# Level masks on the half product in a chunked WKV7 recurrence; additions become copies; turns and key products move inside the levels

## The chip, the cores and the metric
One core of a Trainium2 chip. The metric is the device time of one execution of the whole program in microseconds (us), the median of several executions.

## The reference
The program is two transformer blocks over 512 tokens of width 1024, the second with 256 context tokens beside them. The second block has, as one of its mixers, RWKV-7 with 8 heads of 64 in two directions. Only its scan bears on this case. For each head and token, with a 64x64 state S:

```
sa = S @ a_t
S  = S * w_t + outer(sa, b_t) + outer(v_t, k_t)
y  = S @ r_t
```

Here `a` is minus the normed key, `b` the normed key times a rate, `k` the scaled key and `w` the decay. The context tokens go first and the 512 tokens follow, 768 in all; the backward direction goes through them in reverse. The outputs of both directions are added up.

## The kernel before
The scan is the stage `Wkv` (from L2029). It takes 64 tokens at a time for 8 heads and 2 directions at once, so 16 problems of 64x64, and there are 12 such steps (`STEPS`), of which TensorE runs 11 in a loop and the last one unrolled. The tokens within a chunk depend on one another through a triangular matrix, `lt`; the stage inverts I + `lt` by doubling: blocks of 2 are known (`first_low`), and five levels (`LEVELS`) join blocks of 2, 4, 8, 16 and 32 into blocks of twice the size. The inverse is held as `x` and turned as `xt`.

A level has these parts, each a group of 32 matmuls of 64x64 on TensorE (`step`, L2203):

- `half(lv)`: the part of `lt` that this level joins, `lo`, times `x`, into banks 6 and 7 (L2211). ScalarE copies it to `t1` (L2373).
- `grow(lv)`: `xt` and `t1` into banks 4 and 5 (L2224), added to `x` by VectorE (L2468). There is none in the last level.
- `grow_turned(lv)`: `t1` and `xt` into bank 3 (L2232), added to `xt` by VectorE (L2471).

GpSimd (POOL in the views) makes `lo` for each level, `lt` times the mask `joins` of the level, one or two levels ahead (L2556).

All engines run their own queue in the order of the code and meet at semaphores. Ahead of level 0 TensorE turns three tiles of the step, `vc`, `bt` and `kt`, into banks 6, 7 and 0 (L2184, four transposes each), ScalarE copies them out (L2369), and then come the key products `key_grams` (L2169). `gram(2)` (L2161) stands in level 0, `w_from_state` (L2250) in level 1, the two halves of `w_from_keys` (L2274) in levels 2 and 3, `y_from_state` (L2258) in level 4. After the levels come `first_grams` of the next step (L2161 twice), the product with the inverse (L2307), the turned gram (L2178), and the outputs and state (L2266, L2317, L2321, L2325). Matmuls of the same names that stand in several places are told apart by their place in time.

ScalarE makes the exponentials of the next step in levels 0 and 1 (`decays`, `growths`) and its scaled keys (`scaled`, four activations, L2360) in level 2, and copies `wv` in level 3 (L2382). VectorE has `removal` and `replacement` of the next step in levels 1 to 3, and after the levels, in this order: `reading` (L2412), `low` (mask of `lt`, L2420, and predicated copy to `x`, L2427), `new_keys` (L2402), `up` (predicated copy to `xt`, L2433), `state` (L2439), `outputs` (L2452), `decayed` (L2445). POOL presets `x` and `xt` with the unit matrix (L2518) and makes `kt` in `more_factors` (L2535), the key sums in `key_totals` and `bt` and `vc` in `keyed`.

TensorE's waits in the loop compare a semaphore with a register, which is then raised (`wait`, L2192).

Of the kernel before, what the change touches and what calls it, by code (L numbers as in the profile page):

```python
# [2028 lines left out]
class Wkv(Stage):  # L2029
# [7 lines left out]
    def __init__(self, k, w, y, ksum):  # L2037
# [4 lines left out]
        for name, per in (("exps", 1), ("keyed", 1), ("read", 1), ("keys_scaled", 1), ("new_keys", 1), ("factors", 1), ("more_factors", 1),  # L2042
                          ("key_totals", 1), ("grams", 3), ("tokens", 3), ("token_rows", 3), ("more_grams", 1), ("last_grams", 1),
                          ("presets", 2), ("masked", 3), ("more_masked", 2), ("level_blocks", self.LEVELS),
                          ("level_half", self.LEVELS), ("level_half_copied", self.LEVELS), ("level_summed", sums),
                          ("level_added", sums), ("w_summed", 4), ("w_copied", 1), ("u_summed", 1), ("u_copied", 1),
# [3 lines left out]
    TURNS = {"factors": (1,), "more_factors": (0,), "y_added": (-1,), "masked": (2, 4), "read": (0,), "token_rows": (1, 2),  # L2050
             "level_blocks": tuple(range(5)), "level_half_copied": tuple(range(5)), "level_added": tuple(range(9)),
# [71 lines left out]
    def key_grams(self, i):  # L2123

        return self.kern.psum[:, 2:4, :].rearrange("p e (b k t) -> p b e k t", b=4, k=2)[:, :, :, i, :]
# [5 lines left out]
    @staticmethod  # L2131
    def four(x):
        return x.rearrange("p (b e t) -> p b e t", b=4, e=2)

# [8 lines left out]
    def tensor(self, pe):  # L2143
# [21 lines left out]
        def key_grams():  # L2165
            for c in range(4):
                for e, d in corners:
                    at = c // 2 * 256 + self.home(c, d) * P
                    last = t.matmul(psum[64 * d:64 * d + 64, 2 + e, at:at + P], self.by_dim(w.kt, c, d, e),  # L2169
                                    self.both(w.ar, c, d, e), start=True, stop=True)  # L2170
            return last
# [31 lines left out]
        def step(n, more):  # L2203
            def half(lv):
                if lv:
                    wait("level_added", n, self.sum_of(lv - 1, 0))
                else:
                    wait("token_rows", n, 1)
                wait("level_blocks", n, lv)
                for c, e, d in units:  # L2210
                    last = t.matmul(bank_of(6, d, c, e, self.home(c, d)), self.plain(w.lo[lv % 2], c, e, d), self.plain(w.x, c, e, d),  # L2211
# [3 lines left out]
            def ready(lv):  # L2215
                wait("level_half_copied", n, lv)
                if lv:
                    wait("level_added", n, self.sum_of(lv - 1, 1))
# [3 lines left out]
            def grow(lv):  # L2222
                for c, e, d in units:
                    last = t.matmul(bank_of(4, self.home(c, d), c, e, d), self.turned(w.xt, c, e, d), self.turned(w.t1, c, e, d),  # L2224
# [3 lines left out]
            def grow_turned(lv):  # L2228
                if lv == 0:
                    wait("more_masked", n, 0)  # L2230
                for c, e, d in units:
                    last = t.matmul(self.turned(psum[:, 3, :], c, e, d), self.turned(w.t1, c, e, d), self.turned(w.xt, c, e, d),  # L2232
# [45 lines left out]
            wait("more_factors", n)  # L2278
            turn(6, w.vc)
            turn(7, w.bt)  # L2280
            wait("y_added", n, -1)
            turn(0, w.kt)
            wait("masked", n, 2)
            wait("read", n)
            key_grams().then_inc(self.sem("more_grams"), 1)
            for lv in range(self.LEVELS):
                half(lv)
                if lv == 0:
                    wait("token_rows", n, 2)
# [12 lines left out]
                grow_turned(lv)  # L2302
            if more:
                first_grams(n, 1)
            wait("level_added", n, self.sum_of(last_lv, 1))
# [34 lines left out]
    def scalar(self, act):  # L2340
# [1835 lines left out]
```

## Time and profile before

| | |
|---|---|
| median of 3 runs | 2863.74 us (2863.36 to 2864.04) |
| the profiled execution | 2863.22 us |
| its span | 2861.4 us |
| mean granted TensorE clock over the span | 0.93 |
| TensorE matmul busy over the span | 2508.4 us (88%) |
| VectorE, ScalarE, POOL busy over the span | 1637.7 us, 1215.2 us, 426.4 us |
| the stage of the scan | about 1352 to 1644 us |

The profile shows one execution. Busy time is the time in which at least one instruction of an engine ran. Matmuls overlap one another, so a group of 32 is shown with a time longer than the distance to the next group. In a timeline a bracket at a line's end is the idle time of the engine ahead of it and what ended it; "issue" there is idle time that no wait in the profile explains, and a q behind an engine's name is that engine's sequencer.

### The profile page before, as it was taken

Reading aid. Unit: us, or ns where it says so; the run is one execution under the profiler, and the core shown is the slowest. Engines: PE = TensorE matmul, PEld = TensorE weight load, DVE = VectorE, ACT = ScalarE, POOL = GpSimd, SP = SyncE. Lnnn points to the kernel's source line nnn. Section 1 sums busy time; section 2 is a strip of 40 time slices with the busy share of each in tenths; the row PEclk is TensorE's granted clock in tenths of the full one; section 3 lists DMA queues with packets and bytes.
Section 4 is the critical chain, followed back from the end, with each engine's and each line's share of the span. In section 5 each row is a group of like instructions: output and inputs, shape, how many; then the busy total and the mean of one; then the engine's idle time right before and its main releaser. Section 6 shows DMA issues by size and latency. Waiting matters only on the chain.

```text
span 2861.4 us, 55427 instructions
## 1 busy us (share of the span) xinstructions
PE 2508.4 (88%) x23264; PEld 1945.2 (68%) x23264; DVE 1637.7 (57%) x2360; ACT 1215.2 (42%) x1740; POOL 426.4 (15%) x412
## 2 busy tenths in 40 slices
PE   6979889999978779997888887899977889988996
PEld 5745577787857436785888765777766656767774
DVE  3655535555442274445566564588965355548895
ACT  2433333222231216424333324278864247446784
POOL 1010001000010020002455401122220030012221
PEclk9978989999999779998999988999988899999997
DMA  4246922222211000100000031199863100017995
GB/s 176 89 154 254 351 87 96 96 88 97 93 61 45 25 0 1 78 16 5 2 0 0 10 139 61 68 385 378 339 263 133 66 1 2 25 70 286 355 345 199
DMA packets 63892, 353.33 MB, mean 123 GB/s; under 512 B 15329, under 2 KB 15345, under 8 KB 27248
## 3 DMA queue, kind: packets, MB, share of 16 engines
q1 hardware_dynamic: 41792, 292.60, 26.9%
q0 software_dynamic: 21936, 58.50, 5.5%
q8 instruction: 109, 1.79, 0.2%
q14 instruction: 55, 0.45, 0.0%
HBM read 344.91 MB, written 36.70 MB: 133 GB/s over the span
## 4 chain that ended last, share of the span: by engine, by line
PE 72%; DVE 8%; ACT 5%; issue 4%; PEld 3%; DVEq 3%; DMA 2%; POOL 1%; POOLq 1%; ACTq 1%; PEldq 1%
PE psum L642 13%; PE psum L436 12%; PE psum L3271 9%; PE psum L3293 4%; PE psum L1187 4%; PE psum L1827 3%; PE psum L1206 3%; PE psum L1197 3%; PE psum L2882 2%; PEld psum L436 2%; PE psum L2232 2%; PE psum L1733 2%; PE psum L2211 1%; PE psum L3236 1%; PE psum L1045 1%
## 5 line engine op out<-in xcount | busy, mean ns | idle before, releaser
L436 PE MATMUL psum<-arena_r 128*128 128x512 f32 (+1 forms) x976 | 312.3, 361 | 4.3 <-DVE weight_slots_r L462 4.2
L642 PE MATMUL psum<-arena_r 128*128 128x512 f32 x704 | 250.8, 397 | 10.8 <-issue 4.0
L436 PE MATMUL psum<-arena_r,weight_slots_r 128*128 128x512 f32 (+1 forms) x696 | 249.1, 358 | 0.0
L457 ACT ACTIVATE arena_r<-weight_slots 128x1024 fp32r<-128x1024 f32 x73 | 76.4, 1057 | 334.5 <-PE psum L436 251.1
L642 PE MATMUL psum<-arena_r,weight_slots_r 128*128 128x512 f32 x528 | 209.1, 396 | 0.0
L436 PEld LDWEIGHTS psum<-arena_r 128*128 128x128 f32 x976 | 179.3, 190 | 36.0 <-issue 4.3
L436 PE MATMUL psum<-h_t_r,arena_r 128*128 128x512 f32 (+1 forms) x528 | 192.7, 365 | 0.0
L3225 DVE TENSOR_TENSOR weight_slots_r<-weight_slots,arena_r 128x2048 fp32r<-128x2048 f32 x78 | 177.6, 2290 | 20.1 <-ACT arena_r L3220 19.7
L3225 DVE TENSOR_TENSOR weight_slots_r<-weight_slots,h_t_r 128x2048 fp32r<-128x2048 f32 x72 | 163.9, 2290 | 20.9 <-ACT h_t_r L3220 20.8
L642 PEld LDWEIGHTS psum<-arena_r 128*128 128x128 f32 x704 | 133.8, 190 | 45.6 <-issue 13.6
L1271 DVE TENSOR_REDUCE stat<-psum 128x1 f32<-128x768 f32 (+1 forms) x112 | 98.7, 881 | 108.1 <-PE psum L1187 107.9
L3271 PE MATMUL psum<-weight_slots_r,arena_r 128*128 128x512 f32 x400 | 157.7, 394 | 0.0
L3220 ACT ACTIVATE arena_r<-weight_slots 128x2048 fp32r<-128x2048 f32 x78 | 148.2, 1919 | 17.4 <-DMA weight_slots<-in_weights 16.7
L436 PEld LDWEIGHTS psum<-arena_r,weight_slots_r 128*128 128x128 f32 x696 | 131.7, 189 | 20.3
L3220 ACT ACTIVATE h_t_r<-weight_slots 128x2048 fp32r<-128x2048 f32 x72 | 136.8, 1920 | 17.4 <-DMA weight_slots<-in_weights 16.9
L3271 PE MATMUL psum<-arena_r 128*128 128x512 f32 x416 | 132.2, 399 | 10.1 <-issue 7.5
L642 PE MATMUL psum<-h_t_r,arena_r 128*128 128x512 f32 x352 | 140.3, 399 | 0.0
L1187 PE MATMUL psum<-arena 64*128 64x384 f32 (+2 forms) x416 | 121.0, 532 | 8.6 <-POOL arena L1237 4.9
L3271 PE MATMUL psum<-h_t_r,arena_r 128*128 128x512 f32 x384 | 122.5, 400 | 5.7 <-issue 5.7
L642 PEld LDWEIGHTS psum<-arena_r,weight_slots_r 128*128 128x128 f32 x528 | 100.2, 190 | 22.6
L462 DVE TENSOR_TENSOR weight_slots_r<-weight_slots,arena_r 128x1024 fp32r<-128x1024 f32 x73 | 88.4, 1219 | 45.2 <-ACT arena_r L457 44.3
L3379 POOL DMA_INDIRECT arena<-h_rows,arena x50 | 71.7, 1435 | 274.1 <-PE psum L3236 190.0
(469 smaller groups left out, 5485.0 us busy)
## 6 DMA issues: line engine op xcount, KB each, us to landing
weight_slots<-in_weights SPq DMA_DIRECT2D x277, 1024.0 KB, 6.8
arena<-y_rows POOLq DMA_DIRECT2D x20, 512.0 KB, 7.9
h_rows<-arena POOLq DMA_DIRECT2D x10, 512.0 KB, 2.9
x_keep<-x_t POOLq DMA_DIRECT2D x1, 3072.0 KB, 9.0
x_t<-x_keep POOLq DMA_DIRECT2D x2, 1536.0 KB, 8.6
x_t<-in_x POOLq DMA_DIRECT2D x1, 2048.0 KB, 9.8
out_x<-x_t SPq DMA_DIRECT2D x1, 2048.0 KB, 7.2
arena<-in_toe POOLq DMA_DIRECT2D x1, 1792.0 KB, 7.3
```

The source lines that it names most:

```text
L436: last = self.nc.tensor.matmul(self.bank(n), w[:, kt, :], self.operand(part, kt, a, b), start=(i == 0), stop=(i == len(passes) - 1))
L462: self.nc.vector.tensor_tensor(out=self.tile_weights(self.kern.slots_r, t), in0=self.tile_weights(self.kern.slots, t), in1=self.w_hi[:, t ...
L642: last = nc.tensor.matmul(bank, w(p, k), x(q, k), start=(k == j == 0), stop=(k == n - 1 and j == 2))
L1187: last = t_.matmul(s[:, r, a:b], q, key[:, a:b], start=True, stop=True)
L1197: last = t_.transpose(self.turned_bank(u)[:, i * P:(i + 1) * P], self.probs[:, u % 2, i * P:(i + 1) * P], kern.ident)
L1206: last = t_.matmul(self.out_bank()[64 * e:64 * e + 64, :], self.units[u][2](i), self.probs_t[:, u % 4, i * P:(i + 1) * P], start=(i == 0), ...
L1271: v.reduce_max(kern.row_max[:, par], self.score_bank(u), mybir.AxisListType.XY)
L1827: last = self.nc.tensor.matmul(self.bank(n), w, x, start=(i == 0), stop=(i == len(pairs) - 1))
L3220: self.nc.scalar.activation(self.weights(item)[0], x, ACT.Copy).then_inc(self.rounded[0], 1)
L3225: self.nc.vector.tensor_tensor(out=self.kern.slots_r[:, slot, :], in0=self.kern.slots[:, slot, :], in1=hi.bitcast(F32), op=ALU.subtract).t ...
L3271: last = nc.tensor.matmul(ps[t % 2], x[:, t % 2, kt * P:(kt + 1) * P], w[:, k, :], start=(kt == 0 and i == 0), stop=(kt == KT - 1 and i == 2))
L3293: last = nc.tensor.matmul(ps[5 + half], x[:, t % 2, k * P:(k + 1) * P], w[:, k, half * 512:(half + 1) * 512], start=(k == 0 and i == 0), s ...
```

## The change
The reading and masking within a level changes sides, and much of what stood ahead of the levels goes inside them:

- `lt` keeps a unit diagonal (POOL writes it once, VectorE fills the strict part by a predicated copy). `half` multiplies the whole `lt` with `x`; VectorE then multiplies the result with a mask of the level, which holds the unit matrix too, as it writes `t1` (`joined`). `grow` and `grow_turned` so give the new `x` and `xt` in full, and ScalarE copies them in place of the additions. POOL's five multiplications a step are gone.
- The turns go through bank 2, one at a time: `bt` in level 0, `vc` in level 1, `kt` in level 2. ScalarE copies each after its copies of that level. The key products go to banks 0 and 1 and stand in level 0; `gram(2)` goes to level 1, both halves of `w_from_keys` to level 3.
- On VectorE the masks of the key products stand in level 0, that of `gram(2)` in level 1, `new_keys` of the next step in level 2, `removal` and `replacement` in level 3; after the levels `low` and `up` come first, `reading` after them.
- On POOL `key_totals` and `keyed` start the step.

```diff
-            wait("more_factors", n)
-            turn(6, w.vc)
-            turn(7, w.bt)
-            wait("y_added", n, -1)
-            turn(0, w.kt)
-            wait("masked", n, 2)
-            wait("read", n)
-            key_grams().then_inc(self.sem("more_grams"), 1)
             for lv in range(self.LEVELS):
                 half(lv)
                 if lv == 0:
-                    wait("token_rows", n, 2)
+                    wait("masked", n, 2)
+                    turn(2, w.bt)
+                    wait("more_factors", n)
+                    wait("read", n)
+                    wait("y_added", n, -1)
+                    key_grams().then_inc(self.sem("more_grams"), 1)
+                if lv == 1:
+                    wait("more_masked", n, 0)
                     gram(2).then_inc(self.sem("last_grams"), 1)
-                if lv == 1:
+                    wait("token_rows", n, 0)
+                    turn(2, w.vc)
+                if lv == 2:
                     w_from_state()
-                if lv == 2:
+                    wait("token_rows", n, 1)
+                    turn(2, w.kt)
+                if lv == 3:
                     w_from_keys(0)
-                if lv == 3:
                     w_from_keys(1)
                 if lv == last_lv:
                     y_from_state()
...
+            wait("token_rows", n, 2)
             if more:
                 first_grams(n, 1)
...
         def step(n):
-            for i, (bank, x) in enumerate(((6, w.vr), (7, w.br), (0, w.kr))):
-                act.wait_ge(*self.at("tokens", n, i))
-                s.activation(x, psum[:, bank, :], ACT.Copy).then_inc(self.sem("token_rows"), 1)
             more = n + 1 < self.STEPS
             for lv in range(self.LEVELS):
-                act.wait_ge(*self.at("level_half", n, lv))
-                s.activation(self.two(w.t1), self.by_rows(6), ACT.Copy).then_inc(self.sem("level_half_copied"), 1)
+                if lv < self.LEVELS - 1:
+                    act.wait_ge(*self.at("level_summed", n, self.sum_of(lv, 0)))
+                    s.activation(self.two(w.x), self.by_rows(4), ACT.Copy).then_inc(self.sem("level_grown"), 1)
+                act.wait_ge(*self.at("level_summed", n, self.sum_of(lv, 1)))
+                s.activation(w.xt, psum[:, 3, :], ACT.Copy).then_inc(self.sem("level_grown"), 1)
+                if lv < 3:
+                    act.wait_ge(*self.at("tokens", n, lv))
+                    s.activation((w.br, w.vr, w.kr)[lv], psum[:, 2, :], ACT.Copy).then_inc(self.sem("token_rows"), 1)
...
+        def joined(n, lv):
+            m = w.joins[:, lv * CHUNK:(lv + 1) * CHUNK].rearrange("p (d b t) -> p d b t", d=1, b=1).broadcast_to([P, 2, 4, CHUNK])
+            dve.wait_ge(*self.at("level_half", n, lv))
+            v.tensor_tensor(out=self.squares(w.t1), in0=self.squares_of(6), in1=m, op=ALU.mult).then_inc(
+                self.sem("level_half_masked"), 1)
...
             more = n + 1 < self.STEPS
-            dve.wait_ge(*self.at("more_grams", n))
-            for i, (dst, m) in enumerate(((w.lkt, w.strict), (w.rkt, w.incl))):
-                v.tensor_tensor(out=self.four(dst), in0=self.key_grams(i), in1=spread(m), op=ALU.mult)
-            dve.drain().then_inc(self.sem("more_masked"), 1)
             for lv in range(self.LEVELS):
+                joined(n, lv)
                 if lv == 0:
+                    dve.wait_ge(*self.at("more_grams", n))
+                    for i, (dst, m) in enumerate(((w.lkt, w.strict), (w.rkt, w.incl))):
+                        v.tensor_tensor(out=self.four(dst), in0=self.key_grams(i), in1=spread(m), op=ALU.mult)
+                    dve.drain().then_inc(self.sem("more_masked"), 1)
+                if lv == 1:
                     dve.wait_ge(*self.at("last_grams", n))
                     mask(2, w.rbt, w.incl).then_inc(self.sem("more_masked"), 1)
-                if lv < self.LEVELS - 1:
-                    dve.wait_ge(*self.at("level_summed", n, self.sum_of(lv, 0)))
-                    v.tensor_tensor(out=self.two(w.x), in0=self.two(w.x), in1=self.by_rows(4), op=ALU.add).then_inc(
-                        self.sem("level_added"), 1)
-                dve.wait_ge(*self.at("level_summed", n, self.sum_of(lv, 1)))
-                v.tensor_tensor(out=w.xt, in0=w.xt, in1=psum[:, 3, :], op=ALU.add).then_inc(self.sem("level_added"), 1)
-                if lv in (1, 2) and more:
-                    if lv == 1:
-                        dve.wait_ge(*self.at("exps", n + 1))
-                        dve.wait_ge(*self.at("w_summed", n, 0))
-                    removal(n + 1, lv - 1)
+                if lv == 2 and more:
+                    new_keys(n + 1)
+                if lv == 3 and more:
+                    dve.wait_ge(*self.at("exps", n + 1))
+                    dve.wait_ge(*self.at("w_summed", n, 0))
+                    removal(n + 1, 0)
+                    removal(n + 1, 1)
                 if lv == 3 and more:
                     replacement(n + 1)
             if more:
+                low(n + 1)
+                up(n + 1)
                 dve.wait_ge(*self.at("w_summed", n, 3))
                 reading(n + 1, 0)
                 reading(n + 1, 1)
                 dve.drain().then_inc(self.sem("read"), 1)
-                low(n + 1)
-                new_keys(n + 1)
-                up(n + 1)
             state(n)
             outputs(n)
             decayed(n)
...
         for n in range(self.STEPS):
-            for lv in range(self.LEVELS):
-                m = w.joins[:, lv * CHUNK:(lv + 1) * CHUNK].rearrange("p (a t) -> p a t", a=1).broadcast_to([P, 8, CHUNK])
-                if lv == 0:
-                    pool.wait_ge(*self.at("masked", n, 0))
-                elif lv >= 2:
-                    pool.wait_ge(*self.at("level_half", n, lv - 2))
-                g_.tensor_tensor(out=w.lo[lv % 2].rearrange("p (a t) -> p a t", a=8), in0=w.lt.rearrange("p (a t) -> p a t", a=8),
-                                 in1=m, op=ALU.mult).then_inc(self.sem("level_blocks"), 1)
-                if lv == 1:
-                    key_totals(n)
-                if lv == 2 and n + 1 < self.STEPS:
-                    keyed(n + 1)
+            key_totals(n)
+            if n + 1 < self.STEPS:
+                keyed(n + 1)
```

ScalarE's other work stays where it was: `decays` behind the copies of level 0, `growths` behind those of level 1, `scaled` behind those of level 2, the copy of `wv` behind those of level 3.

## Rows read from the trace of the kernel before
**Rows 1.** Busy time by engine over the stage; then granted clock and DMA.
```profile
1350.00:1640.00 290.00, 248.68 (x10484) 231.15 (x10487) 179.06 (x308) 97.74 (x190) 155.20 (x164) 0.97 0.00 1
```
**Rows 2.** Timeline of TensorE, one steady step: start, duration, engine, line, count.
```profile
1456.69 1.55 PE L2184 MATMUL psum<-consts,arena 128*128 128x128 f32 x12 [0.51 <-POOLq L2536]
1458.17 1.10 PE L2169 MATMUL psum<-rstd,arena 64*64 64x128 f32 x32
1459.10 0.64 PE L2211 MATMUL psum<-arena 64*64 64x64 f32 x32
...
1460.63 0.69 PE L2224 MATMUL psum<-arena 64*64 64x64 f32 x32 [0.42 <-ACT arena L2373]
1461.12 1.13 PE L2232 MATMUL psum<-arena 64*64 64x64 f32 x32
1462.30 0.69 PE L2211 MATMUL psum<-arena 64*64 64x64 f32 x32
...
1473.61 1.09 PE L2232 MATMUL psum<-arena 64*64 64x64 f32 x30
...
1474.56 0.63 PE L2161 MATMUL psum<-rstd,arena 64*64 64x64 f32 x29
...
1475.01 0.68 PE L2161 MATMUL psum<-arena,rstd 64*64 64x64 f32 x31
...
1477.81 0.69 PE L2317 MATMUL psum<-arena 64*64 64x64 f32 x32 [0.55 <-DVE arena L2427]
...
1483.88 0.69 PE L2224 MATMUL psum<-arena 64*64 64x64 f32 x32 [0.42 <-ACT arena L2373]
```
**Rows 3.** Timeline of ScalarE in the same step.
```profile
1457.36 1.57 ACT L2369 ACTIVATE arena<-psum 128x512 f32<-128x512 f32 x3 [3.64 <-PE psum L2184]
...
1463.06 0.60 ACT L2373 ACTIVATE arena<-psum 128x512 f32<-128x512 f32 x1 [2.13 <-PE psum L2211]
...
1466.79 1.64 ACT L2360 ACTIVATE arena<-weight_slots,x_t 128x128 f32<-128x128 f32 x4
```
**Rows 4.** Timeline of VectorE in the same step.
```profile
1462.30 0.69 DVE L2471 TENSOR_TENSOR arena<-arena,psum 128x512 f32<-128x512 f32 x1 [0.23 <-PE psum L2232]
...
1476.36 0.69 DVE L2420 TENSOR_TENSOR arena<-psum,x_t 128x512 f32<-128x512 f32 x1 [0.19 <-issue]
1476.97 0.71 DVE L2427 COPY_PREDICATED arena<-x_t,psum 128x512 f32<-128x512 int32 x1
1477.58 0.74 DVE L2402 TENSOR_TENSOR arena<-arena 128x256 f32<-128x256 f32 x2
1478.51 0.75 DVE L2433 COPY_PREDICATED arena<-x_t,psum 128x512 f32<-128x512 int32 x1 [0.19 <-issue]
1479.16 0.66 DVE L2439 TENSOR_TENSOR arena<-arena,psum 128x512 f32<-128x512 f32 x1
1479.75 0.91 DVE L2452 TENSOR_TENSOR h_t<-h_t,psum 128x256 f32<-128x256 f32 x2
1480.83 0.94 DVE L2445 TENSOR_TENSOR arena<-arena 128x512 f32<-128x512 f32 x1 [0.17 <-issue]
```
**Rows 5.** Timeline on entry: ScalarE, then the VectorE operation that its drain releases.
```profile
1349.04 0.61 ACT L2353 ACTIVATE arena<-weight_slots 128x512 f32<-128x512 f32 x1
...
1349.81 0.43 DVE L2407 SCALAR_TENSOR_TENSOR rstd<-x_t,arena 128x256 f32<-128x256 f32 x1 [2.72 <-ACTq L2354]
```
**Rows 6.** Timeline of POOL in the steady step, and VectorE in the last step.
```profile
1476.41 0.61 POOL L2518 COPY arena<-x_t 128x512 f32<-128x512 f32 x1 [2.62 <-PE psum L2307]
...
1479.94 2.95 POOL L2556 TENSOR_TENSOR arena<-arena,x_t 128x512 f32<-128x512 f32 x2 [0.18 <-issue]
...
1643.31 0.69 DVE L2445 TENSOR_TENSOR arena<-arena 128x512 f32<-128x512 f32 x1 [0.17 <-issue]
```
**Rows 7.** First step: TensorE's timeline, then busy times and granted clock just after.
```profile
1383.03 0.63 PE L2266 MATMUL psum<-arena 64*64 64x64 f32 x27 [1.89 <-issue]
...
1384.00:1386.00 2.00, 2.00 (x77) 1.88 (x66) 0.69 (x1) 0.00 (x0) 2.00 (x2) 0.50 0.03 8
```

More of the change, by code:

```diff
@@ L2133, in four, with half_of, squares, squares_of @@
         return x.rearrange("p (b e t) -> p b e t", b=4, e=2)
+    @staticmethod
+    def half_of(x, c, e, d):
+        r, at = 64 * Wkv.home(c, d), d * 256 + c // 2 * P + e * 64
+        return x[r:r + 64, at:at + 64]
+    @staticmethod
+    def squares(x):
+        return x.rearrange("p (d b t) -> p d b t", d=2, b=4)
+    def squares_of(self, first):
+        return self.kern.psum[:, first:first + 2, 0:256].rearrange("p d (b t) -> p d b t", b=4)
     def by_rows(self, first):
@@ L2205, in half @@
                 if lv:
[L2206 to L2209, printed above, removed]
+                    wait("level_grown", n, self.sum_of(lv - 1, 0))
                 for c, e, d in units:
-                    last = t.matmul(bank_of(6, d, c, e, self.home(c, d)), self.plain(w.lo[lv % 2], c, e, d), self.plain(w.x, c, e, d),
+                    last = t.matmul(bank_of(6, d, c, e, self.home(c, d)), self.plain(w.lt, c, e, d), self.plain(w.x, c, e, d),
                                     start=True, stop=True)
@@ L2223, in grow @@
                 for c, e, d in units:
-                    last = t.matmul(bank_of(4, self.home(c, d), c, e, d), self.turned(w.xt, c, e, d), self.turned(w.t1, c, e, d),
+                    last = t.matmul(bank_of(4, self.home(c, d), c, e, d), self.turned(w.xt, c, e, d), self.half_of(w.t1, c, e, d),
                                     start=True, stop=True)
@@ L2228, in grow_turned @@
             def grow_turned(lv):
-                if lv == 0:
-                    wait("more_masked", n, 0)
                 for c, e, d in units:
-                    last = t.matmul(self.turned(psum[:, 3, :], c, e, d), self.turned(w.t1, c, e, d), self.turned(w.xt, c, e, d),
+                    last = t.matmul(self.turned(psum[:, 3, :], c, e, d), self.half_of(w.t1, c, e, d), self.turned(w.xt, c, e, d),
                                     start=True, stop=True)
@@ L2424, in low @@
             dve.wait_ge(*self.at("grams", n, 1))
-            mask(0, w.lt, w.strict).then_inc(self.sem("masked"), 1)
             dve.wait_ge(*self.at("presets", n, 0))
+            v.copy_predicated(out=self.four(w.lt), mask=spread(w.strict.bitcast(I32)),
+                              data=self.by_head(*self.GRAMS[0])).then_inc(self.sem("masked"), 1)
             v.copy_predicated(out=self.four(w.x), mask=spread(w.first_low.bitcast(I32)),
@@ L2507, in keyed @@
             if n:
-                pool.wait_ge(*self.at("last_grams", n - 1))
+                pool.wait_ge(*self.at("tokens", n - 1, 1))
             for d in (0, 1):
@@ L2543, in key_totals @@
             pool.drain().then_inc(self.sem("key_totals"), 1)
+        g_.tensor_copy(w.lt.rearrange("p (a t) -> p a t", a=8), eye)
+        pool.drain()
         preset_plain(0)
```

29 lines of the change are left out of this document (13 added, 16 removed).

## Prediction
> **What bounds the kernel now.** I read the views from coarse to fine. The grouped chain of waits names the stage that the change touches: the recurrence, whose busy times stand in [rows 1]. There are 12 steps (768 tokens in chunks of 64), run one after another, in 290 us of a 2861.4 us span; TensorE is busy in 86% of it and its granted clock is 0.97, nearly all at the upper of its two levels (2.4 GHz). So nothing outside this stage moves. The next view is one steady step in order of time, engine by engine. In [rows 2] the `grow` group of level 0 (L2224) starts at 1460.63 and again at 1483.88: a step is 23.25 us. From there to the last `grow_turned` (L2232 at 1473.61) is 12.98 us, four levels of 3.245 us; from 1473.61 round to the next 1483.88 is 10.27 us, which I call the boundary.
>
> In a level the path goes round: `grow` issues 0.49 us, `grow_turned` follows, its end lets `half` (L2211) start 1.67 us after `grow`; `half` needs 0.76 us to the start of the ScalarE copy [rows 2, 3], which takes 0.60 us, and 0.22 us later TensorE starts `grow` again: 1.67 + 0.76 + 0.60 + 0.22 = 3.25. The handoff into a matmul group is 0.13 us behind one wait (L2427 ends at 1477.68, L2317 starts at 1477.81 [rows 2, 4]) and 0.22 us behind two. VectorE has slack in the levels and hardly any in the boundary, where its operations from L2420 to L2445 stand nearly back to back [rows 4].
>
> **The change, part by part.** I place everything from the start of `grow` of level 0, as time 0, and use the same engine orders as the code after the change.
>
> *The half product.* The ScalarE copy (0.60) becomes a VectorE multiply by a mask. The nearest row is L2420, the same form (128x512, PSUM times a constant): 0.69 [rows 4]. Its bounds are 0.42 below (one of the two 256-column operations of L2402: 0.74 less a pitch of 0.32) and 0.94 above (L2445). I take 0.69, so +0.09 a level if nothing else binds. The additions of 0.69 on VectorE become ScalarE copies of 0.60; `half` then waits for one semaphore in place of two and starts at 0.76 + 0.60 + 0.13 = 1.49 after `grow`, not 1.67. A bare level is thus 1.49 + 0.76 + 0.69 + 0.22 = 3.16, 0.09 less than now.
>
> *Level 0 to 1.* ScalarE now has in order: copy of x (starts 0.76), of xt (1.67: 0.49, and 1.18 from L2232 at 1461.12 to the operation that it releases, L2471 at 1462.30 [rows 2, 4]), then of the first turned tile at 2.16, ending 2.76 (ScalarE's pitch is 0.49, from three copies in 1.57 [rows 3]). TensorE: `half(1)` 1.49, `gram(2)` 1.95 to 2.42, then it waits for that copy, as there is one bank for turns: turn at 2.76 + 0.13 = 2.89, issued until 3.38 (12 transposes take 1.48 to the next group, so 0.49 a turn [rows 2]). `grow(1)` stands behind it in TensorE's queue: 3.38, against 3.245 now. The VectorE masks of the key products (two at 0.61) end by 1.1 and bind nobody. Level 1 to 2 has the same shape (copy ends 6.14, turn 6.27 to 6.76): `grow(2)` at 6.76. Together +0.27 a step.
>
> *Level 2 to 3, the largest term.* VectorE has `new_keys` of the next step between its mask of level 2 and that of level 3. It waits for the four scaled tiles, which ScalarE still makes at level 2, now behind two level copies and a turned tile; those copies wait for `grow(2)` and `grow_turned(2)`, so ScalarE cannot be ahead. From `grow(2)`: 0.49 + 1.18 to the copy of xt, two pitches 0.98, the four scalings 1.64 [rows 3], the handoff of a drained ScalarE to VectorE 0.16 (L2353 ends 1349.65, L2407 starts 1349.81 [rows 5]), `new_keys` with its drain 0.93 (L2402 at 1477.58 to L2433 at 1478.51 [rows 4]), the mask 0.69, two waits 0.22. Sum 6.29, so `grow(3)` at 13.05, where a level takes 3.245 now: +3.05 a step. Queued behind the waiting VectorE instruction is only the mask, and all of TensorE waits for that. Now `new_keys` costs nothing there, since it stands in the boundary.
>
> *Level 3 to 4.* ScalarE: x 13.81, xt 14.72, then the copy of `wv` 15.21 to 15.80. TensorE's `y_from_state` waits for it (15.93) and issues for 0.93, about the pace of L2232, which has as many matmuls of this shape (1473.61 to L2161 at 1474.56 [rows 2]). `grow_turned(4)` at 16.86, 3.81 after `grow(3)` against 3.245: +0.57. `removal` and `replacement` on VectorE fit in before `half(4)` is done at 15.3.
> Levels in all: 16.86 against 12.98, +3.88 a step.
>
> *The boundary*, from `grow_turned(4)`. The first products of the next step end 2.08 after it (L2161 at 1475.01 + 0.68). VectorE now starts `low` at 2.20, not after `reading`: two predicated copies at a pitch of 0.61, the second ending 3.53 (the first, formerly a multiply of 0.69, is now a form of 0.71: nothing). The state products follow at 3.53 + 0.13 = 3.66, where they start 4.20 after it today [rows 2], and `half(0)` at 5.09. The turns and key products no longer precede `half(0)`. But its mask on VectorE stands behind `up` 3.45, `reading` 4.10 (0.94), `state` 5.04, `outputs` 5.63 (0.59 later), `decayed` 6.71 (1.08 later) [rows 4]. `decayed` takes 0.94 now beside a POOL multiply and 0.69 in the last step, where POOL is idle [rows 4, 6]; the POOL multiplies by level masks (five a step) are gone, so I take 0.69 + 0.17. Mask at 7.57, end 8.26, `grow(0)` at 8.48: the boundary is 8.48 against 10.27, -1.80. The key products, which wait for `y_added` (6.6), start at 6.75 and last 0.93: not late. The `preset` on POOL ends at 3.4 (L2518: 2.80 after 1473.61, and 0.61 [rows 6]) and `more_factors` well ahead of 6.7. POOL sheds work off the path otherwise: zero.
> The Trainium skill, page "SBUF — State Buffer", section "Who interferes with whom", says that a VectorE instruction with two SBUF inputs blocks against a GpSimd instruction that reads SBUF; the two lengths of `decayed` agree. Were it not so, the boundary would be 0.25 us longer, 3 us in all.
>
> *Sum without the clock.* Per step +3.88 - 1.80 = +2.08, in 11 steps that have a next one: +22.9. The last step has no `new_keys`: +0.5. On entry two of three turns and `gram(2)` leave the way to the first `grow`, at half clock: twice (0.98 + 0.47) = 2.9 off. Together +20.5.
>
> *The clock.* After the last `w_from_keys` (issued until about 10.2) TensorE would stand idle until 13.05, some 2.8 us in every step. [Rows 7]: in the first step TensorE was idle for 1.89 us ahead of 1383.03, and the granted clock was 0.50 (1.2 GHz) in 1384 to 1386. Gaps of 0.55 and 0.51 a step in the steady part [rows 2] left it at the upper level. A fall at 13.05 doubles `grow` and `grow_turned` of level 3: 0.49 + 0.93 = 1.4 us. I take it in three steps of four: 11 x 0.75 x 1.4 = +11.5. The bounds are zero, and two levels' worth in each step, 11 x 2.8 = 31.
> The Trainium skill ("TensorE: Matmul & The Clock Gate", section "HAM oscillation — how this bites in real kernels") warns of idle gaps longer than the one that I expect here. By its rule the clock would stay up and the sum would be +20.5. The 1.89 us of this trace speak against relying on it.
>
> Total +32.0. The profiled execution took 2863.22 us (2861.4 span and 1.8 around it), 0.5 below the median of 2863.74; so 2895.2 by the execution and 2895.7 by the median. **Forecast 2895.**
>
> **Rivals.** (a) The stall is there and the clock holds: 2863.7 + 20.5 = 2884. For it: the gap is broken at both ends by busy groups; against: the shorter gap of [rows 7]. (b) The clock falls in every step for the longer bound: 2863.7 + 20.5 + 31 = 2915. For it: no row shows that the work of one level brings the clock back; against: the mean of 0.97 in [rows 1], which holds the entry's low stretch too. (c) The other side: the boundary is bound by TensorE alone, VectorE's tail being done by then. From `grow_turned(4)`: 3.37 until the state products, 1.43 for three groups, 0.47 + 0.49 + 0.93 for `half(0)`, turn and key products, 6.7 in all, so -3.57 a step against +3.88 in the levels: 11 x 0.31 - 2.4 = +1, 2865. It decides only where VectorE gets from the start of `low` to the mask in under 3.6 us; by [rows 4] it takes 5.4. (d) The edit does not do what I read: `new_keys` does not hold the mask of level 3, since the scaled tiles are ready in time. Then a step is 2.08 - 3.05 = -0.97, 11 x 0.97 + 2.4 = 13 less, 2851. It decides as soon as the wait for scaled keys is under 1.2 us; ScalarE's order speaks against it, and only a slip in my reading for it.
>
> **How the numbers follow.** Forecast 0.62, (a) 0.19, (b) 0.08, (c) 0.05, (d) 0.06. A time within 0.2% (5.7 us) can't be told from no change. Slower by more: 0.62 + 0.19 + 0.08 = 0.89; within: 0.05; faster: 0.06. The mask's bounds of -0.27 and +0.25 act on five levels, but in levels 1, 2 and 4 the turned tile or `wv` binds, so about two count: 11 x 2 x 0.26 = 6 us each way. Range: from (a) less 6 and a further 4 for the handoffs, 2874, to (b), 2915. It leaves out (c), (d) and the far half of (b), 0.15.
>
> **What will show it.** In the timeline of a steady step: a VectorE wait of over 4 us ahead of `new_keys`, released by ScalarE, between the masks of levels 2 and 3; a TensorE wait of some 2.8 us ahead of `grow(3)`; `grow` to `grow` 3.4, 3.4, 6.3; the boundary 8.5; a step of 25.3 us at the upper clock; granted clock at 0.50 in pieces behind the long gap. Wrong if the step is under 23.3, if `grow(3)` follows `grow(2)` within 4 us, or if the stage's clock stays at 0.97 or above while the time passes 2890.

## The result, and the profile after

| | before | after |
|---|---|---|
| median | 2863.55 us (2862.1 to 2864.04, 4 runs) | 2900.09 us (2895.25 to 2906.37, 4 runs) |
| ratio | | 1.0140, 95% interval 1.0118 to 1.0163 |
| profiled execution | 2863.22 us | 2901.67 us |
| its span | 2861.4 us | 2899.7 us |

The change costs 36.5 us between the medians; 2895 was forecast, in a range of 2874 to 2915. The ratio on record is not the quotient of the two medians, which is 1.0128 and lies in its interval.

The stage in the same window as [rows 1] has granted clock 0.92 for 0.97, and POOL's work is more than halved. Columns as there.

```profile
1350.00:1640.00 290.00, 226.74 (x9149) 210.36 (x9153) 138.47 (x235) 109.66 (x210) 67.32 (x100) 0.92 0.00 1
```

TensorE after the change, one steady step in order of time, against [rows 2]. L2233 is `grow`, L2239 `grow_turned`, L2220 `half`, L2173 `gram`, L2196 a turn, L2257 `w_from_state`, L2281 both halves of `w_from_keys`, L2265 `y_from_state`, L2181 the key products.

```profile
1499.14 0.69 PE L2233 MATMUL psum<-arena 64*64 64x64 f32 x32 [0.59 <-DVE arena L2453]
...
1501.11 0.68 PE L2173 MATMUL psum<-rstd,arena 64*64 64x64 f32 x32
1502.03 0.63 PE L2196 MATMUL psum<-consts,arena 128*128 128x128 f32 x4 [0.24 <-ACT arena L2386]
1502.59 0.69 PE L2233 MATMUL psum<-arena 64*64 64x64 f32 x32
...
1506.03 0.69 PE L2233 MATMUL psum<-arena 64*64 64x64 f32 x32
...
1508.00 1.48 PE L2281 MATMUL psum<-arena 64*64 64x64 f32 x32
1512.16 0.69 PE L2233 MATMUL psum<-arena 64*64 64x64 f32 x32 [2.68 <-DVE arena L2453]
...
1515.04 1.15 PE L2265 MATMUL psum<-rstd,arena 64*64 64x64 f32 x32 [0.71 <-ACT x_t L2395]
1515.99 1.07 PE L2239 MATMUL psum<-arena 64*64 64x64 f32 x30
...
1523.58 1.10 PE L2181 MATMUL psum<-rstd,arena 64*64 64x128 f32 x32 [1.05 <-DVEq L2474]
1525.27 0.69 PE L2233 MATMUL psum<-arena 64*64 64x64 f32 x32 [0.58 <-DVE arena L2453]
```

Read the starts of L2233: 1499.14, 1502.59, 1506.03, 1512.16, and L2239 of the last level at 1515.99. The four distances are 3.45, 3.44, 6.13 and 3.83, 16.85 in all, against 12.98. From 1515.99 to the next 1525.27 is the boundary, 9.28, against 10.27. The step is 26.13 us. It is the one of the ten steady steps (1 to 10) without a fall of the clock in level 3, though TensorE waits 2.68 us there as in the others.

VectorE in level 3 and the boundary of the step before it (L2415 `new_keys`, L2453 the level mask, L2439 and L2441 `low`, L2447 `up`, L2425 `reading`, L2459 `state`, L2472 `outputs`, L2465 `decayed`), against [rows 4]:

```profile
1482.13 0.76 DVE L2415 TENSOR_TENSOR arena<-arena 128x256 f32<-128x256 f32 x2 [4.84 <-ACTq L2374]
1483.02 0.69 DVE L2453 TENSOR_TENSOR arena<-psum,x_t 128x512 f32<-128x512 f32 x1
...
1492.05 0.75 DVE L2439 COPY_PREDICATED arena<-x_t,psum 128x512 f32<-128x512 int32 x1 [3.67 <-PE psum L2173]
...
1493.94 1.66 DVE L2425 TENSOR_TENSOR rstd<-arena 128x256 f32<-128x256 f32 x2
1495.72 0.69 DVE L2459 TENSOR_TENSOR arena<-arena,psum 128x512 f32<-128x512 f32 x1
...
1497.41 0.69 DVE L2465 TENSOR_TENSOR arena<-arena 128x512 f32<-128x512 f32 x1 [0.17 <-issue]
```

VectorE waits 4.84 us for ScalarE's scaled keys, with the mask of level 3 behind the wait. `reading` takes 1.66 us; in the kernel before it takes 0.75:

```profile
1475.42 0.75 DVE L2412 TENSOR_TENSOR rstd<-arena 128x256 f32<-128x256 f32 x2
```

In the changed kernel POOL has beside it the multiply of `more_factors`, and behind that the additions of `key_totals`:

```profile
1493.13 1.28 POOL L2553 TENSOR_TENSOR arena<-arena 128x512 f32<-128x512 f32 x1
1494.59 1.61 POOL L2559 TENSOR_TENSOR h_t<-h_t,arena 128x256 f32<-128x256 f32 x2 [0.18 <-issue]
```

The granted clock over two windows of this step, columns as in [rows 1], and the `grow` after the wait:

```profile
1482.00:1484.00 2.00, 0.06 (x4) 0.10 (x5) 1.75 (x5) 0.08 (x1) 0.00 (x0) 0.80 0.01 4
1484.00:1486.00 2.00, 2.00 (x55) 2.00 (x57) 0.97 (x3) 0.60 (x1) 0.00 (x0) 0.50 0.00 0
```
```profile
1483.94 1.13 PE L2233 MATMUL psum<-arena 64*64 64x64 f32 x32 [2.69 <-DVE arena L2453]
```

32 matmuls take 1.13 us in place of 0.69: TensorE waits 2.69 us and then works at half clock. This step has the longest fall, 5.83 us from `grow(3)` to `grow_turned(4)`; most have 5.05.

Over the whole stage the two profiled executions compare so, from the starts of the matmul groups:

| | before | after | difference |
|---|---|---|---|
| first product of the stage to the first `grow` | 11.57 | 6.63 | -4.9 |
| step 0 | 26.41 | 27.64 | +1.2 |
| steps 1 to 10 | 232.65 | 273.56 | +40.9 |
| levels of the last step, unrolled | 12.94 | 14.61 | +1.7 |

That is +38.9 of a span that grew by 38.3.

### The profile page after: what moved, and what is told of

Read it like the earlier page. It is cut to its first block, busy times and chain, and to the rows that moved or that the text cites. A ratio compares the mean times of both kernels' runs of the same rounds, so it can differ in the third digit from the quotient of the medians.

```text
span 2899.7 us, 55320 instructions
## 1 busy us (share of the span) xinstructions
PE 2516.8 (87%) x23264; PEld 1952.8 (67%) x23264; DVE 1612.4 (56%) x2312; ACT 1243.4 (43%) x1788; POOL 343.0 (12%) x353
## 4 chain that ended last, share of the span: by engine, by line
PE 69%; DVE 9%; ACT 5%; issue 3%; DVEq 3%; PEld 3%; DMA 3%; ACTq 2%; POOL 1%; PEldq 0%; POOLq 0%
PE psum L642 13%; PE psum L436 12%; PE psum L3282 9%; PE psum L1187 4%; PE psum L3304 4%; PE psum L1827 3%; PE psum L1206 3%; PE psum L1197 3%; PE psum L2893 2%; PE psum L2239 2%; PEld psum L436 2%; DMA weight_slots<-in_weights 2%; PE psum L1733 2%; PE psum L418 1%; PE psum L1045 1%
## 5 line engine op out<-in xcount | busy, mean ns | idle before, releaser
L436 PEld LDWEIGHTS psum<-h_t_r,arena_r 128*128 128x128 f32 x528 | 99.2, 188 | 16.4 <-issue 0.5
```

The source lines that it names most:

```text
L436: last = self.nc.tensor.matmul(self.bank(n), w[:, kt, :], self.operand(part, kt, a, b), start=(i == 0), stop=(i == len(passes) - 1))
```

## The experiments

All times are beside runs of the kernel before on the same chip, which there took 2856 to 2860 us in the median and not 2863.55, so ratios are compared. Diffs are against the changed kernel unless said otherwise.

**e1: `new_keys` back behind the levels.**

```diff
-                if lv == 2 and more:
-                    new_keys(n + 1)
...
                 low(n + 1)
+                new_keys(n + 1)
                 up(n + 1)
```

> The changed kernel, but VectorE makes the next step's keys (new_keys) behind the mask of x after the levels, where they stood before the change, and no longer between the level masks of levels 2 and 3. My theory: the wait for the scaled keys inside the levels costs 2.9 us a step (grow(2) to grow(3) is 6.13 us in the trace after, 3.44 between its neighbours), and the idle TensorE behind it brings the clock down, another 1.2 us (grow(3) to grow_turned(4) is 5.05 in steps with a fall and 3.83 in the one without). Both go: levels 14.0 us in place of 18.06; the boundary grows by new_keys, 0.93, to 10.2; a step is 24.2 in place of 27.33. In all about 2867 to 2870 us, and the granted clock of the stage back at 0.97. The rival, that the levels are slow because the mask on the half product and the copies lengthen every level, gives the boundary's +0.93 and no gain in the levels: about 2910.

Measured: ratio 1.0070 (1.0049 to 1.0091), median 2876.48 us. A steady step without a fall of the clock has levels of 3.44, 3.44, 3.16 and 3.88, 13.92 in all, and a boundary of 10.38: 24.30, as expected. The stall is gone and the kernel is still slower than before, because the levels stayed 0.9 us over their old 12.98 and because the clock still falls. The time was missed: 2867 to 2870 is a ratio of 1.001 to 1.002. The clock's recovery was forecast wrongly: in 1400 to 1600, where the kernel before has 1.00, it is 0.95. Six of the ten steady steps have a fall, now in level 0. The key products ahead of it wait longer than in the changed kernel for `y_added`, but they do so ahead of the steps without a fall too (2.15 to 2.17 us), so that this wait brings the fall about is argued and not shown:

```profile
1498.44 1.66 PE L2181 MATMUL psum<-rstd,arena 64*64 64x128 f32 x32 [2.16 <-DVEq L2474]
1500.13 1.13 PE L2233 MATMUL psum<-arena 64*64 64x64 f32 x32
```

With falls the mean of steps 1 to 10 is 24.90. The profiled execution was the fastest of the five, 2865.54 us, so its step is nearer to the old one than the median tells.

**e2: scaled keys earlier, `new_keys` left in level 2.**

```diff
                 if lv == 0 and more:
                     decays(n + 1)
+                    scaled(n + 1, 0, 1)
                 if lv == 1 and more:
                     growths(n + 1)
-                if lv == 2 and more:
-                    scaled(n + 1, 0, 1, 2, 3)
+                    scaled(n + 1, 2, 3)
```

> The changed kernel, but ScalarE scales the next step's keys in two halves behind its work of levels 0 and 1 (it has about 0.9 us free in each), not all four behind level 2. new_keys stays between the masks of levels 2 and 3. My theory: what hurts is when the scaled keys are ready and not where new_keys stands, so the wait vanishes, new_keys hides in level 2, and the clock stays up: levels 14.0, boundary 9.3 as after the change, a step 23.3; about 2858 us, a little faster than the kernel before. Rival: new_keys itself (0.93 us) ahead of the mask of level 3 keeps a part of the stall; then grow(2) to grow(3) is over 3.9 and the time over 2865.

Measured: ratio 1.0002 (0.9992 to 1.0013), median 2859.4 us. Levels 3.44, 3.44, 3.31, 3.84 and a boundary of 9.27: steps of 23.30. The clock in 1400 to 1600 is 1.00. VectorE's wait for the keys is 1.38 us and ends ahead of the next mask, which now waits for TensorE:

```profile
1464.97 0.76 DVE L2415 TENSOR_TENSOR arena<-arena 128x256 f32<-128x256 f32 x2 [1.38 <-ACTq L2374]
1466.49 0.69 DVE L2453 TENSOR_TENSOR arena<-psum,x_t 128x512 f32<-128x512 f32 x1 [0.76 <-PE psum L2220]
```

So two lines on ScalarE take back the whole loss, 1.4%. The place of `new_keys` in level 2 costs 0.15 us at most (3.31 against 3.16 in e1); the time at which its input comes was the cause. The small gain over before that I expected is not there: 2858 was set against 2863, and the ratio is one. My figure for the step was right (23.3), and beside the 23.25 of before it left no room for a gain.

**e3 and e3b: the wait stays, TensorE is kept busy in it.** Five turns (e3), or three long matmuls (e3b, shown here), behind `w_from_keys` in level 3.

```diff
                     w_from_keys(0)
                     w_from_keys(1)
+                    wait("token_rows", n, 2)
+                    if more:
+                        for _ in range(3):
+                            t.matmul(psum[:, 2, :], w.kt[:, 0:P], w.kt, start=True, stop=True)
...
-            wait("token_rows", n, 2)
             if more:
                 first_grams(n, 1)
```

> The changed kernel, with five further turns of a tile (20 transposes, 2.45 us, their result is not used) on TensorE in level 3, once the third turned tile is copied out, so that TensorE is not idle while it waits for the mask of level 3. The wait itself stays. My theory: the falls of the clock come from that idle time. With it filled the granted clock stays at 1.00 in the steady steps, grow(3) to grow_turned(4) is 3.8 in every step and not 5.05, and the time is about 2888, 11 to 12 us less than after the change, with less spread between runs. Rival: the falls have another cause, or the 1.2 us in level 3 are no matter of the clock; then nothing changes, 2900, or it is slower by what the transposes delay.

Measured for e3: ratio 1.0224 (1.0205 to 1.0243), median 2922.52 us, so slower where 2888 was expected. Level 3 has 3.83 or 3.84 in each of the 11 steps, which is what my theory said of the clock; but the boundary is 10.3 to 14.1. The rows show why, TensorE in order of time:

```profile
1529.10 0.68 PE L2342 MATMUL psum<-arena,x_t 64*64 64x64 f32 x32
1534.42 1.13 PE L2224 MATMUL psum<-arena 64*64 64x64 f32 x32 [4.64 <-issue]
```

It stands for 4.64 us ahead of `half(0)`, a group that has no wait of its own. Such a gap of 4.5 to 4.9 us stands in every other step, five in all. The experiment had brought in a cost of its own, and the falls of the clock lay behind that.

> As the filled kernel before (e3), but the fill is three matmuls of 128x512 and not 20 transposes. In e3 grow(3) to grow_turned(4) was 3.83 us in all 11 steps and no fall of the clock lay in level 3, yet TensorE stood idle for up to 4.64 us ahead of half(0) with nothing that it waited for, in five of the steps, the boundary rose to 10.3 to 14.1 us, and the time to 2922. My theory: the fall in level 3 comes from idle time, and the new idle time ahead of half(0) comes from the longer loop body (its 20 further matmuls and weight loads have to be fetched). With a fill of three instructions level 3 stays at 3.83, the boundary is back at 9.3, and the time is 0.4% under the kernel after: a ratio to before of about 1.010. Rival: the idle time ahead of half(0) comes from the fill's use of TensorE or of bank 2; then it stays and the ratio is 1.02.

Measured for e3b: ratio 1.0129 (1.0106 to 1.0151), median 2892.24 us. The idle time ahead of `half(0)` is gone, and with it the extra in the boundary. From step 2 to step 9 the step is 26.14 or 26.15 every time, the clock in 1400 to 1600 is 1.00, and the wait is filled to its end (the view counts the three matmuls as six; columns of the first line as in [rows 1]):

```profile
1400.00:1600.00 200.00, 175.34 (x6697) 150.34 (x6699) 100.74 (x172) 77.67 (x149) 46.60 (x68) 1.00 0.00 0
```
```profile
1505.41 2.84 PE L2309 MATMUL psum<-arena 128*128 128x512 f32 x6
1508.19 0.69 PE L2233 MATMUL psum<-arena 64*64 64x64 f32 x32
```

`grow(2)` to `grow(3)` is 6.15, so the wait itself is as long as in the changed kernel (6.13), and level 3 behind it is 3.83 or 3.84 in place of 5.05. Steps 1 to 10 have a mean of 26.11 against 27.36 and 27.38 in two profiles of the changed kernel. The falls cost 1.25 us a step, 12 to 13 us in ten. The ratio of the whole run, for which 1.010 was expected, cannot tell this from the changed kernel's (1.0140 and 1.0149 against 1.0129, with overlapping intervals); the steps can. That the idle time in e3 is the fetching of a longer loop body fits both runs, 20 added turns against 3 matmuls; that fetching is what fills it was not measured.

**e4 and e4b: POOL out of VectorE's way in `reading`.** e4 has the first hunk alone.

```diff
                 preset_plain(n + 1)
+                more_factors(n + 1)
                 preset_turned(n + 1)
-                more_factors(n + 1)
...
         def key_totals(n):
+            pool.wait_ge(*self.at("read", n))
```

> The changed kernel, but POOL makes kt (more_factors) ahead of the preset of xt and not behind it, so during level 4 and not while VectorE does reading. In the trace after, reading took 1.66 us for its two operations beside that POOL multiply, 0.75 in the trace before. My theory, also by the Trainium skill (SBUF - State Buffer, section Who interferes with whom), is that the POOL operation holds up VectorE, 0.9 us a step in the boundary: reading back at 0.75, boundary 8.4 in place of 9.28, about 2890 us. Rival: reading is slow for another reason (it writes the tile that TensorE reads), then the boundary stays at 9.3 and the time at 2900. If POOL's multiply now meets a VectorE operation of level 3 or 4, the gain is smaller.

Measured for e4: ratio 1.0144 (1.0127 to 1.0161), median 2898.65 us. `reading` fell to 1.30, not to 0.75, and the boundary to 8.90, not to 8.4. The two rows, VectorE and POOL:

```profile
1494.83 1.30 DVE L2425 TENSOR_TENSOR rstd<-arena 128x256 f32<-128x256 f32 x2
```
```profile
1494.03 1.83 POOL L2559 TENSOR_TENSOR h_t<-h_t,arena 128x256 f32<-128x256 f32 x2
```

With `more_factors` away, `key_totals` moved up and is beside all of `reading`. The time did not show the gain of 0.4 us a step: 2890 was expected.

> As e4 (more_factors ahead of the preset of xt on POOL), and key_totals on POOL waits besides until VectorE has done reading. In e4 reading took 1.30 us: more_factors had moved away but key_totals, two further POOL additions, had moved up beside it (1.66 with more_factors beside it, 0.75 before the change). My theory, that a VectorE operation with two SBUF inputs waits for a POOL operation that reads SBUF: reading is 0.75 now, the boundary 8.4 (after the change 9.28, e4 8.90), a step 26.5 and less where the clock holds, ratio to before about 1.011. Rival: reading is slow of itself at this place; then the boundary stays at 8.9. Possible catch: key_totals then overlaps decayed, which has two SBUF inputs too, and gives back 0.2 to 0.3.

Measured for e4b: ratio 1.0107 (1.0087 to 1.0126), median 2885.52 us. `reading` is 0.75 and POOL starts behind it:

```profile
1481.93 0.75 DVE L2425 TENSOR_TENSOR rstd<-arena 128x256 f32<-128x256 f32 x2
```
```profile
1482.79 1.60 POOL L2560 TENSOR_TENSOR h_t<-h_t,arena 128x256 f32<-128x256 f32 x2 [1.62 <-DVEq L2503]
```

The boundary is 8.34 to 8.39 in seven of the ten steady steps (8.71 and 8.77 in two, 8.18 ahead of the unrolled last step). The same two VectorE operations took 1.66, 1.30 and 0.75 as POOL's two neighbours were taken away one by one, so the length was POOL's doing. `decayed` stayed at 0.69, so the catch that was feared did not come.

**e6: the first part of the change alone, on the kernel before.** Diff against the kernel before, its core:

```diff
-                act.wait_ge(*self.at("level_half", n, lv))
-                s.activation(self.two(w.t1), self.by_rows(6), ACT.Copy).then_inc(self.sem("level_half_copied"), 1)
+                if lv < self.LEVELS - 1:
+                    act.wait_ge(*self.at("level_summed", n, self.sum_of(lv, 0)))
+                    s.activation(self.two(w.x), self.by_rows(4), ACT.Copy).then_inc(self.sem("level_grown"), 1)
+                act.wait_ge(*self.at("level_summed", n, self.sum_of(lv, 1)))
+                s.activation(w.xt, psum[:, 3, :], ACT.Copy).then_inc(self.sem("level_grown"), 1)
...
             for lv in range(self.LEVELS):
+                joined(n, lv)
                 if lv == 0:
...
-                if lv in (1, 2) and more:
+                if lv in (2, 3) and more:
```

> The kernel before with only the first part of the change: lt keeps its unit diagonal, VectorE masks the half product, ScalarE copies x and xt, POOL's level multiplies are gone. Turns, key products, grams and keys stay where they were; removal of the next step moves from levels 1 and 2 to levels 2 and 3, so that it waits for nothing. My theory of the bare level: 1.49 + 0.76 + 0.69 + 0.22 = 3.16 against 3.245, so levels of 12.6 against 12.98; the mask of level 0 stands behind the two masks of the key products on VectorE, 0.8 us more in the boundary; decayed without a POOL multiply beside it gives back 0.25. A step is 23.4, the same as before within 0.2 (ratio 1.000 to 1.001). Rival, that the mask on the half product lengthens the levels (0.69 on VectorE for 0.60 on ScalarE): levels over 13.0 and a step of 24 or more, ratio 1.004.

Measured: ratio 1.0043 (1.0027 to 1.0059), median 2870.28 us. The ratio is the rival's, and its reason is not: three levels are 3.15, as forecast (3.16). What I had missed stands elsewhere. Level 3 is 3.84, because `wv` is copied behind the copy of `xt` here too, a term that I had reckoned for the whole change and forgot for this part. The boundary is 10.81, which is what had been reckoned (10.27 + 0.8 - 0.25), but partly by luck. `decayed` did not shorten, it became longer, with `key_totals` beside it on POOL. That costs nothing here: VectorE waits 0.51 us behind it for the key products. What gives time back is that TensorE's turns start 5.83 us after `grow_turned(4)`, where they start 6.34 after it in the kernel before (1473.61 in [rows 2], and the row below), so that the mask behind the masks of the key products costs 1.0 us and not 0.8.

```profile
1479.95 1.54 PE L2184 MATMUL psum<-consts,arena 128*128 128x128 f32 x12 [0.51 <-POOLq L2536]
```

The rows of e6:

```profile
1473.41 0.69 PE L2236 MATMUL psum<-arena 64*64 64x64 f32 x32 [0.51 <-DVE arena L2455]
...
1476.29 1.15 PE L2270 MATMUL psum<-rstd,arena 64*64 64x64 f32 x32 [0.71 <-ACT x_t L2397]
1477.24 1.07 PE L2244 MATMUL psum<-arena 64*64 64x64 f32 x30
...
1483.07 1.55 PE L2197 MATMUL psum<-consts,arena 128*128 128x128 f32 x12 [0.51 <-POOLq L2554]
```
```profile
1483.95 1.27 DVE L2467 TENSOR_TENSOR arena<-arena 128x512 f32<-128x512 f32 x1 [0.17 <-issue]
1485.72 1.29 DVE L2482 TENSOR_TENSOR arena<-psum,x_t 128x512 f32<-128x512 f32 x2 [0.51 <-PE psum L2182]
```
```profile
1483.06 1.60 POOL L2559 TENSOR_TENSOR h_t<-h_t,arena 128x256 f32<-128x256 f32 x2 [0.18 <-issue]
```

**e5b: all repairs at once.** e2, e4b, and on ScalarE:

```diff
+                if lv == 3:
+                    act.wait_ge(*self.at("w_summed", n, 2))
+                    s.activation(self.four(w.wv), self.by_head(0, 0), ACT.Copy).then_inc(self.sem("w_copied"), 1)
                 if lv < self.LEVELS - 1:
                     act.wait_ge(*self.at("level_summed", n, self.sum_of(lv, 0)))
```

> The changed kernel with four moves at once: the scaled keys in halves behind levels 0 and 1 (e2), more_factors ahead of the preset of xt and key_totals behind reading (e4b), and the ScalarE copy of wv ahead of the copies of level 3, so that y_from_state does not wait for it. My theory: from e2 a step is 23.30 (levels 14.02, boundary 9.27); the POOL moves take 0.9 off the boundary, the early wv takes 0.5 off grow(3) to grow_turned(4) (3.84 to 3.3). A step is 21.9 against 23.25 before: 11 x 1.35 = 15 us less than before, a ratio of 0.995. Since scaled now waits for a later key_totals at level 0, up to 0.5 us a step may come back there. Rival: the boundary is bound elsewhere and wv is not what y_from_state waits for; then 23.3 and no difference from before.

Measured: ratio 0.9934 (0.9919 to 0.9949), median 2838.71 us. Levels 3.44, 3.44, 3.31, 3.22, boundary 8.38: steps of 21.79, where 21.9 and a ratio of 0.995 were expected. This version beats both kernels. Level 3 went from 3.84 to 3.22, so `wv` was what `y_from_state` waited for.

**After again, and e5c: the turned tile between the copies of x and xt.** e5c is e5b with this besides; the diff is against e5b.

```diff
+                if lv < 3:
+                    act.wait_ge(*self.at("tokens", n, lv))
+                    s.activation((w.br, w.vr, w.kr)[lv], psum[:, 2, :], ACT.Copy).then_inc(self.sem("token_rows"), 1)
                 act.wait_ge(*self.at("level_summed", n, self.sum_of(lv, 1)))
                 s.activation(w.xt, psum[:, 3, :], ACT.Copy).then_inc(self.sem("level_grown"), 1)
-                if lv < 3:
-                    act.wait_ge(*self.at("tokens", n, lv))
-                    s.activation((w.br, w.vr, w.kr)[lv], psum[:, 2, :], ACT.Copy).then_inc(self.sem("token_rows"), 1)
```

> The changed kernel as it is, once more, for a ratio beside the next run on one chip and for how regular its falls of the clock are. My theory: levels 3.44, 3.44, 6.13 us in every steady step, and 3.83 to 5.83 for level 3 as the fall of the clock meets it or not; boundary 9.3; ratio to before 1.012 to 1.016. Rival: the falls in nine of ten steady steps were chance of one execution; then most steps have 3.83 in level 3 and the ratio is about 1.009.

Measured: the changed kernel again has a ratio of 1.0149 (1.0134 to 1.0165), median 2902.37 us, as expected. All ten steady steps of this profile have a fall of the clock, nine with 5.04 or 5.05 in level 3 and one with 5.83, so the falls of the first profile were no chance of one execution.

> As the kernel with four moves (e5b), and ScalarE copies the turned tile of a level between the copies of x and xt, not behind both. In levels 0 and 1 TensorE waits for that copy before it turns the next tile into the one bank, and grow of the next level stands behind the turn: 3.44 us where the level without it takes 3.15 to 3.16 (e6). The turned tile is ready before the copy of x, so it can go first. My theory: levels 0 and 1 at 3.16 to 3.2, a step 21.2 to 21.3 in place of 21.79, about 5.5 us less than e5b: ratio to before 0.991. Rival: the copy of xt, now 0.1 later, or the turn itself (0.49 issued behind half) is what makes 3.44; then nothing changes, 0.993.

Measured: ratio 0.9917 (0.9902 to 0.9932), median 2836.87 us. Levels 3.16, 3.17, 3.16, 3.22 and boundary 8.38: most steps take 21.08 to 21.12, so also level 2 gained. TensorE no longer waits ahead of the turn:

```profile
1514.97 0.68 PE L2173 MATMUL psum<-rstd,arena 64*64 64x64 f32 x32
1515.58 0.66 PE L2196 MATMUL psum<-consts,arena 128*128 128x128 f32 x4
1516.16 0.69 PE L2233 MATMUL psum<-arena 64*64 64x64 f32 x32
```

This is the fastest kernel of the study, 23 us under the kernel before. Its interval overlaps that of e5b; the steps tell them apart, 21.08 against 21.79.

## Why the prediction was right, step by step

| term of the sum, us a step | forecast | measured |
|---|---|---|
| level 0 to 1, and 1 to 2 | 3.38 each | 3.44 each |
| level 2 to 3 | 6.29 | 6.13 |
| level 3 to 4 | 3.81 | 3.83 |
| levels in all | 16.86 | 16.85 |
| boundary | 8.48 | 9.28 |
| falls of the clock, mean (measured by difference) | 1.05 | 1.23 |
| step, mean of 1 to 10 | 26.4 | 27.36 |

*The largest term.* The wait of `new_keys` for the scaled keys, with the mask of level 3 behind it, was named and sized from rows of before: +3.05 against +2.88 (6.13 less 3.245). e2 moves the scalings on ScalarE and nothing else and gives the 1.4% back. Shown.

*One bank for turns, and `wv`.* +0.14 a level forecast and +0.2 measured; +0.57 and +0.58. e5c and e5b remove each by order on ScalarE alone and the levels come down to 3.16 and 3.22. Shown. Rival (c), a boundary bound by TensorE alone, would have given 6.7; the fastest boundary between two steps of the loop that any run had is 8.34. Rival (d) fell with the 4.84 us.

*The bare level.* 3.16 forecast, 3.15 in e6. The mask on the half product did not cost time.

*The boundary, mis-sized by 0.8.* I carried `reading` over at 0.94 with its drain, since [rows 4] have it so for two such operations, and looked for POOL only at `decayed`, where the blow was lifted as forecast (0.69). The same rule of the Trainium skill ("SBUF — State Buffer", "Who interferes with whom") that I quoted for `decayed` speaks against `reading`, which has two inputs in SBUF as well and which the change sets beside `more_factors` and `key_totals`: 1.66 for 0.75, and 0.75 again in e4b. In the one step with 1.33 `up` starts later, and from the start of `low` to that of `state` it is 3.67 us in that step as in the others. The step of the prediction that failed is the sentence on POOL: `more_factors` is "well ahead", true of its own deadline and blind to its neighbour. 0.8 us a step, some 8 to 9 us in all.

*The clock.* The place and the cause are shown by e3b: with TensorE busy in the wait there is no fall, which also answers rival (a). What makes a single step keep its clock in spite of the wait is not shown: the step of the first profile without a fall has the same 2.68 us of it, so the length of the gap alone does not decide. The size was near: a fall costs 1.2 us where 1.4 was taken, and they come in nine or all of ten steady steps where three of four were taken. The rule of the Trainium skill ("TensorE: Matmul & The Clock Gate", "HAM oscillation — how this bites in real kernels") on longer idle gaps, which I weighed against [rows 7], would have let the clock stay up; 2.68 us of idle time were enough here in nine of ten steady steps, and in all ten of the second profile.

*Entry, and the total.* -2.9 was forecast for the entry, -4.9 came in the first profile after and -3.2 in the second; the first had its clock back earlier. Step 0 grew by 1.2 us and not by 3.1, because in the kernel before it took 26.41, with the gap and the fall of [rows 7] in its boundary; I had taken it for a step like the others. On the other side steps 1 to 10 grew by 40.9 for a forecast of 31.3 (about 8 for the boundary, 2 for the falls), and the last step by 1.7 for 0.5. In sum +38.9 for +32.0, and the medians differ by 2 us less than the profiled executions. That 2900 came so near to 2895 is thus in part luck: errors of some 4 us on one side, and 2 us between the profiled execution and the median, stand against 11 us on the other.

## What to carry to other kernels

In strict queues the cost of moving an operation is set by when its input is made on the other engine, and by what is queued behind its wait. Follow the input back through that engine's order, including the work that the same change puts ahead of it. When operations of VectorE with two inputs in SBUF, or of POOL, move against one another, list the new neighbours of every operation of the stretch and not only of the one that looked long. A short wait in each step of a loop that is bound by TensorE can cost more than its length, since the clock can fall (here 1.25 us a step on top of the wait); read the granted clock beside the group after the gap.

## What the hardware showed that I had not expected

- 20 more transposes in a loop of TensorE made it stand 4.5 to 4.9 us ahead of a group that waits for nothing, in five steps; three longer matmuls in their place did not. What fills that time is open.
- The falls of the clock changed their place with the idle time. With the stall out of the levels (e1), they came in level 0, in six steps of ten, behind the 2.16 us of idle time ahead of the key products; in the other four the same idle time had no fall behind it.
- Executions of one kernel scatter: e1 took 2865.5 to 2883.1 us over five runs, and e2, with a clock of 1.00 in its steady steps, 2852.8 to 2865.7 over ten. The steps of a trace tell apart what such medians do not.
